# First w1 tile in two halves around the norm's transposes, and three w1 tiles for block 0 ahead of block 1's, in the even layers of a diffusion backbone step

## The chip, the cores and the metric

One Trainium2 chip, all 8 cores. The metric is the device time of the slowest core in microseconds. Each core works on 1536 tokens of its own and never talks to the others; the weights are the same on all.

## The reference, cut to what matters

```python
def run_trunk(x, cond, ...):                 # DEPTH = 4 layers, D_MODEL = 1024, D_FF = 4096
    for l in range(DEPTH):
        sh1, sc1, g1, sh2, sc2, g2 = ada_mod(cond, w_ada[l], b_ada[l])   # silu(cond) @ w + b
        h = x * (1 + sc1) + sh1
        if l % 2 == 0:
            xa, ga, ub, vb = split(h @ w_in_ab[j], 4)
            ya = lru_mixer(xa, ga, ...)      # conv of width 4, gates, a scan each way, gelu gate
            yb = sgu_mixer(ub, vb, ...)      # gelu(u) * (ws @ layer_norm(gelu(v)) + bs)
            mix = concatenate([ya, yb]) @ w_out_ab[j]
        else:
            mix = fourier_mixer(h) @ w_out_c[j]
        x = layer_norm(DEEPNORM_ALPHA * x + g1 * mix, ...)
        h = x * (1 + sc2) + sh2
        f = square(relu(h @ ffn_w1[l])) @ ffn_w2[l]
        x = layer_norm(DEEPNORM_ALPHA * x + g2 * f, ...)
```

## The kernel before

The 1536 tokens of a core are three blocks of 512 columns: blocks 0 and 1 are unit 0 (1024 tokens), block 2 is unit 1 (two prompts of 256). The stream `XS` (float32) and its modulated bf16 copy `HB` are held transposed, eight chunks of 128 channels by tokens. A matmul is 128x128 weights by 128x512 tokens; a *group* is eight of them (one per channel chunk) into one of 8 PSUM banks (`pb`). Weights come as tiles of 1024 KB into a ring of four slots (`RING`), loaded on GpSimd's queue; a load waits until the last product that reads the slot's old tile is done.

The order of work is one list of steps, made by `work_order` in Python. Every engine walks the list and issues its own part of each step; each engine is strictly in order, and semaphores tie them. `o.bank` deals out the PSUM bank that was used longest ago and notes what must have emptied it; TensorE waits for that before the first product into it. `background` is a list of generators that `drive(background, n)` advances by n pieces: the norms of finished blocks (`ln_parts`): the sums (`sum`), statistics (`lnstat`), then TensorE's transposes of the two statistics rows into PSUM (`lnrow`), then for each pair of chunks VectorE's `lnmul` and `lnsub` and ScalarE's two activations into `HB` (`lnh`). `two_steps` drives two pieces.

In an even layer unit 0 goes first through the mixer and the output projection `oproj`; then the w1 part of the MLP for blocks 0 and 1 is issued interleaved with the mixer of block 2. The generator `lru(l, 1, tiles)` is that mixer: for each of four channel quarters p the gates (`gr`, `gi`: one product each per direction on `xcb`, the bf16 copy that ScalarE casts from the convolution's result), `exp`, two scans on VectorE, `xa` and `ga` groups of w_in_ab tiles 0 and 1, `asq`, `asqrt`, `gx`, `u`. It yields "x", "c", "g", "n", "c", "i", "q", "u" in turn; `mixer_part` advances it to the next yield. Then come the spatial-gating products (`v`, `ug`, `mx`) and block 2's output projection.

`w1_stream` is the list of w1 groups for blocks 0 and 1; `more(n)` issues n of its groups, each followed by two pieces of background. A w1 tile (fq, 0 to 7) has four groups (fl) per block. A group ends in a square on ScalarE and a *hidden product* on VectorE (relu times square) which empties the bank. The first tile of a block is issued by `w1_four`: the step `w1x` runs over the eight chunks outside and the four groups inside, so that a product needs only the chunk of `HB` that it reads, and wants four banks at its start. `ada` steps are the products for the modulation vectors, 32 matmuls of 128x2 per w_ada tile.

In the trace, L944 is every matmul but the transposes (L1099), L1135 and L1138 are ScalarE's activations and copies (L1138 among them the cast to `xcb`), L1292, L1297, L1300 VectorE's helpers, L1424 the scans, L1559 the ring loads.

## Time and profile before

| | |
|---|---|
| median of 3 runs | 2163.87 us |
| the runs | 2287.33, 2163.87, 2147.09 us |
| profiled execution | 2128.06 us |
| its span on the slowest core (core 5) | 2126.5 us |
| spans of the other cores | 2112.1 to 2125.4 us |
| TensorE busy | 1944.3 us, 91%, 11280 matmuls |
| VectorE, ScalarE, GpSimd busy | 52%, 39%, 10% |
| mean load of the 16 DMA engines | 92 GB/s |

All rows are of core 5 and of the profiled execution, 2128.06 us: 1.6 us of it lie outside the span. The two even layers have the same order of work around the change; in layer 0 it lies at 216 to 389 us of the span, in layer 2 at 1235 to 1405. In a timeline a bracket behind a row is the idle time of that engine before it, and what released it. Rows of one engine in a row overlap a little, since the end of a matmul is modelled.

### The profile page before, as it was taken

How to read it: one execution, taken by the hardware profiler on the slowest of the kernel's cores; microseconds unless marked ns; L12 is line 12 of the kernel's file. 1: busy time of each engine (PE TensorE's matmuls, PEld its weight loads, DVE VectorE, ACT ScalarE, POOL GpSimd, SP SyncE). 2: the span in 40 equal slices, each digit the busy share in tenths (PEclk: the TensorE clock that was granted, in tenths of full speed). 3: DMA queues.
4: the chain of work that ended last, by engine and by line, in shares of the span. 5: the costliest groups of instructions: out<-in, count | busy, mean ns of one | idle time of the engine just before them, and what ended most of it. 6: DMA issues, size and time to landing. Idle time of an engine off the chain costs nothing.

```text
span 2126.5 us, 26750 instructions; the slowest of 8 cores (2112.1 to 2126.5 us)
## 1 busy us (share of the span) xinstructions
PE 1944.3 (91%) x11280; PEld 948.1 (45%) x11280; DVE 1111.2 (52%) x1729; ACT 837.3 (39%) x1306; POOL 202.7 (10%) x258
## 2 busy tenths in 40 slices
PE   1578789999999999999988879999999998999997
PEld 0234334445454544444444434444445454444446
DVE  0686774641257465322678777555124846632235
ACT  1774673420025443310278557343002454332013
POOL 1002001100001310000011110110000031000000
PEclk9889899999999999999999989999999999999999
DMA  8872277486562045574352426738456302423212
GB/s 178 162 127 40 43 123 133 83 133 122 117 179 65 1 74 111 114 139 80 65 107 48 82 40 114 142 73 148 80 104 173 85 1 40 71 49 60 40 42 98
DMA packets 32031, 195.88 MB, mean 92 GB/s; under 512 B 3596, under 2 KB 6180, under 8 KB 11304
## 3 DMA queue, kind: packets, MB, share of 16 engines
q0 software_dynamic: 23184, 163.85, 43.2%
q1 hardware_dynamic: 8728, 30.33, 4.2%
q8 instruction: 89, 1.46, 0.3%
q14 instruction: 30, 0.25, 0.0%
HBM read 351.64 MB, written 6.34 MB: 168 GB/s over the span
## 4 chain that ended last, share of the span: by engine, by line
PE 69%; DVE 14%; DMA 7%; ACT 7%; issue 3%; SPq 0%; POOL 0%; ACTq 0%; DVEq 0%
PE pb L944 68%; DVE XS L1292 4%; ACT BIG L1135 3%; DVE BIG L1300 2%; DMA RING<-w_ada 2%; DMA XS<-xin 2%; DVE BIG L1424 2%; DMA RING<-w_in_ab 1%; ACT BIG L1138 1%; ACT L1135 1%; DVE BIG L1292 1%; DVE XS L1300 1%; DVE RING L1300 1%; ACT HB L1135 1%; PE pb L1099 1%
## 5 line engine op out<-in xcount | busy, mean ns | idle before, releaser
L944 PE MATMUL pb<-BIG,RING 128*128 128x512 bf16 (+1 forms) x3968 | 865.9, 376 | 5.1 <-DVE BIG L1292 2.4
L944 PE MATMUL pb<-HB,RING 128*128 128x512 bf16 x3648 | 830.2, 387 | 21.3 <-DVE BIG L1300 5.1
L944 PEld LDWEIGHTS pb<-BIG,RING 128*128 128x128 bf16 x3968 | 383.3, 99 | 427.4 <-issue 17.1
L944 PEld LDWEIGHTS pb<-HB,RING 128*128 128x128 bf16 x3648 | 358.8, 100 | 464.4 <-issue 43.3
L1300 DVE SCALAR_TENSOR_TENSOR BIG<-pb,BIG 128x512 bf16<-128x512 f32 x384 | 259.7, 689 | 317.8 <-ACT BIG L1135 317.2
L1300 DVE SCALAR_TENSOR_TENSOR XS<-pb,MOD,XS 128x512 f32<-128x512 f32 (+1 forms) x196 | 143.7, 738 | 501.5 <-PE pb L944 501.5
L1135 ACT ACTIVATE BIG<-pb 128x512 bf16<-128x512 f32 (+1 forms) x432 | 249.6, 596 | 386.5 <-PE pb L944 369.8
L1135 ACT ACTIVATE HB<-XS 128x512 bf16<-128x512 f32 (+1 forms) x196 | 121.7, 622 | 636.1 <-DVE XS L1300 623.1
L1292 DVE TENSOR_TENSOR XS<-XS,pb 128x1024 f32<-128x1024 f32 (+1 forms) x200 | 230.8, 1173 | 9.6 <-PE pb L1099 6.6
L944 PE MATMUL pb<-BIG 128*128 128x512 bf16 (+4 forms) x472 | 111.9, 371 | 63.7 <-ACT BIG L1138 43.5
L1135 ACT ACTIVATE HB<-XS,B2T,G2T 128x512 bf16<-128x512 f32 x168 | 127.5, 807 | 86.5 <-DVE XS L1292 86.5
L1559 POOL DMA_DIRECT2D RING<-ffn_w x82 | 43.7, 533 | 944.8 <-PE pb L944 944.8
L1596 POOL TENSOR_TENSOR HB<-HB,XS 128x512 f32<-128x512 f32 x78 | 99.9, 1281 | 179.2 <-DVE XS L1300 177.2
L944 PEld LDWEIGHTS pb<-BIG 128*128 128x128 bf16 (+2 forms) x472 | 44.1, 101 | 116.2 <-ACT BIG L1138 50.8
L1297 DVE TENSOR_SCALAR XS<-XS,PT 128x512 f32<-128x512 f32 x168 | 85.6, 538 | 0.0
L1135 ACT ACT_TABLE_LOAD x66 | 84.7, 1283 | 2.2 <-PEq L794 1.1
L944 PE MATMUL pb<-SCB,RING 128*128 128x2 bf16 x1536 | 45.0, 163 | 43.6 <-DMA RING<-w_ada 43.6
L1135 ACT ACTIVATE BIG<-pb,SMALL 128x512 f32<-128x512 f32 x96 | 64.9, 742 | 31.6 <-DVE BIG L1416 12.6
L1292 DVE TENSOR_TENSOR BIG<-BIG 128x1024 f32<-128x1024 f32 (+2 forms) x72 | 61.4, 871 | 16.9 <-ACT BIG L1135 15.5
L944 PEld LDWEIGHTS pb<-SCB,RING 128*128 128x128 bf16 x1536 | 43.8, 96 | 51.6 <-DMA RING<-w_ada 45.8
L944 PEld LDWEIGHTS pb<-ONESB,HB 128*128 128x128 bf16 x768 | 40.9, 97 | 51.9 <-ACT HB L1135 19.9
L1559 POOL DMA_DIRECT2D RING<-w_ada x48 | 26.0, 543 | 362.9 <-PE pb L944 362.9
(80 smaller groups left out, 881.6 us busy)
## 6 DMA issues: line engine op xcount, KB each, us to landing
RING<-ffn_w POOLq DMA_DIRECT2D x82, 1024.0 KB, 8.6
RING<-w_ada POOLq DMA_DIRECT2D x48, 1024.0 KB, 12.0
RING<-w_in_ab POOLq DMA_DIRECT2D x15, 1024.0 KB, 12.3
RING<-w_out_ab POOLq DMA_DIRECT2D x8, 1024.0 KB, 11.2
BIG<-pd SPq DMA_DIRECT2D x4, 2048.0 KB, 16.5
BIG<-w_out_c SPq DMA_DIRECT2D x4, 2048.0 KB, 8.3
XS<-xin SPq DMA_DIRECT2D x8, 512.0 KB, 40.3
yout<-XS SPq DMA_DIRECT2D x8, 512.0 KB, 2.8
```

What stands on the lines that cost most here:

```text
L944: return q.run(e.matmul(out, lhsT=lhsT, rhs=rhs, start=start, stop=stop, **kw))
L1099: ins = q.run(e.transpose(banks[bk[0]][:, i * 128:(i + 1) * 128], lns(b)[:, c + i:c + i + 1].broadcast_to([128, 128]), IDENT[:]))
L1135: return q.run(e.activation(out=out, in_=in_, func=func, bias=bias, scale=scale))
L1138: return q.run(e.copy(out=out, in_=in_))
L1292: return q.run(e.tensor_tensor(out=out, in0=in0, in1=in1, op=op))
L1297: return q.run(e.tensor_scalar(out=out, in0=in0, scalar1=s1, scalar2=s2, op0=op0, op1=op1))
L1300: return q.run(e.scalar_tensor_tensor(out=out, in0=in0, scalar=scalar, in1=in1, op0=op0, op1=op1))
L1424: q.run(e.tensor_tensor_scan(out=m.ig[d][:, ::way], data0=m.ra[d][:, ::way], data1=m.mu[d][:, ::way], initial=PT[:, r:r + 1] if u == 0 els ...
L1559: q.run(e.dma_start(out=RING[:, t.slot, :], in_=w)).then_inc(*q.mark("ring%d" % t.slot, "ld", t.uid, by=16))
L1596: q.run(e.tensor_tensor(out=zsum(b), in0=zpart(dcs[0], b) if n == 1 else zsum(b), in1=zpart(dcs[n], b), op=ALU.add)).then_inc(*q.mark("acc ...
```

## The change

`w1_four` emits its `w1x` step twice, for channel chunks 0 to 3 and 4 to 7; banks and tile are waited for in the first half only. For block 0 of an even layer a callback stands between the halves (two pieces of background: block 1's `lnrow` and the first `lnmul`), and one piece of background is driven ahead of each of the four squares. In `w1_stream` the order of tiles becomes 0, 1, 2 for block 0, then 0, 1, 2 for block 1, then 3 to 7 for both. To hold three tiles, w1 tile 2 is loaded in the place where w_in_ab tile 1 was; that one is loaded when tile 0 is done with block 1. The mixer part with the first input gates and the second convolution now comes after block 1's statistics, and the numbers of groups between mixer parts change. The even layers alone have the callback and the new order; every `w1_four` has the two halves.

```diff
--- before.py
+++ after.py
@@ -235,12 +235,18 @@
         need(2 * l, b)
         o.step("w1", l, fq, b, fl, w1t[fq], o.bank("w1.hid", l, fq * 4 + fl, b))
 
-    def w1_four(l, fq, b):
+    def w1_four(l, fq, b, between=None):
+
 
         need(2 * l, b)
         bks = [o.bank("w1.hid", l, fq * 4 + fl, b) for fl in range(4)]
-        o.step("w1x", l, fq, b, w1t[fq], bks)
+        o.step("w1x", l, fq, b, w1t[fq], bks, 0)
+        if between:
+            between()
+        o.step("w1x", l, fq, b, w1t[fq], bks, 1)
         for fl in range(4):
+            if between:
+                drive(background)
             o.step("w1", l, fq, b, fl, None, bks[fl])
 
     def w2_group(l, dcs, n, b, t, late=False, pool=False, mid=None):
@@ -438,15 +444,14 @@
                 w1t[1] = o.load("ffn_w1", l, 1)
             if dc == 7:
                 o.release(wo1, "op", l, 1, 7)
-                tiles[1] = o.load("w_in_ab", j, 1)
-        mixer_part()
+                w1t[2] = o.load("ffn_w1", l, 2)
 
         def w1_stream():
-            queue = [(0, 0), (1, 0), (0, 1), (1, 1)] + [(fq, b) for fq in range(2, 8) for b in BLOCKS[0]]
+            queue = [(fq, b) for b in BLOCKS[0] for fq in range(3)] + [(fq, b) for fq in range(3, 8) for b in BLOCKS[0]]
             late = None
             for fq, b in queue:
                 if fq == 0:
-                    w1_four(l, fq, b)
+                    w1_four(l, fq, b, two_steps if b == 0 else None)
                 for fl in range(4):
                     if fq:
                         w1_group(l, fq, b, fl)
@@ -454,6 +459,8 @@
                         o.release(w1t[fq], "w1", l, fq * 4 + 3, 1)
                         if fq in (2, 4):
                             late = ada_load(l if ada_next[l] < 12 else l + 1)
+                        elif fq == 0:
+                            tiles[1] = o.load("w_in_ab", j, 1)
                         else:
                             w1t[fq + 2] = o.load("ffn_w1", l, fq + 2)
                     elif fl == 3 and b == 0 and late:
@@ -471,20 +478,21 @@
 
         need(2 * l, 0)
         two_steps()
-        more(4)
+        mixer_part()
+        more(12)
         for i in range(4):
             at, p = mixer_part()
-            more(1)
+            more(2)
         while (at, p) != ("u", 4):
             at, p = mixer_part()
-            more(2 if at == "n" else 1)
+            more({"n": 2, "c": 0, "q": 0}.get(at, 1))
         trickle(len(xq), 1)
         tu = o.load("w_in_ab", j, 2)
         for _ in gv:
             more(1)
         wo0 = o.load("w_out_ab", j, 0)
         for i, _ in enumerate(sgu_mix(l, 1, tu)):
-            more(1)
+            more(i % 2)
         wo1 = o.load("w_out_ab", j, 1)
         wout[l] = [wo0, wo1]
         for dc in oproj(l, 2):
@@ -1041,12 +1049,13 @@
                     ins = mm(banks[bk[0]][:], sv[:, kc, (dc % 4) * 128:(dc % 4 + 1) * 128], src, kc == 0, kc == KC - 1)
                 ins.then_inc(*q.mark("group_full", "op", l, b, dc))
             elif k == "w1x":
-                l, fq, b, t, bks = a
-                for bk in bks:
-                    q.bank(bk)
-                q.wait_ge("ld", t.uid)
+                l, fq, b, t, bks, half = a
+                if half == 0:
+                    for bk in bks:
+                        q.bank(bk)
+                    q.wait_ge("ld", t.uid)
                 sv = slot(t, 8)
-                for kc in range(KC):
+                for kc in range(half * 4, half * 4 + 4):
                     q.wait_ge("h", 2 * l, b, kc)
                     for fl in range(4):
                         ins = mm(banks[bks[fl][0]][:], sv[:, kc, fl * 128:(fl + 1) * 128], HB[:, kc, blk(b)], kc == 0, kc == KC - 1)
```

**TensorE, from the end of block 1's output projection to the gates of block 2's third mixer step.** `HB,RING` products of 128x512 are w1 groups of eight (with one xa or ga group of the mixer here and there), `IDENT,LNS` are block 1's norm transposes, `BIG` products are the gates (gr, gi), `ONESB,HB` and `ONES,HB` the sums of the statistics. Before:

```order
L944 MATMUL pb<-BIG 128x512 x2
L944 MATMUL pb<-ONESB,HB 128x1 x12
L944 MATMUL pb<-ONES,HB 128x1 x4
L944 MATMUL pb<-HB,RING 128x512 x32
L1099 MATMUL pb<-IDENT,LNS 128x128 x8
L944 MATMUL pb<-HB,RING 128x512 x24
L944 MATMUL pb<-BIG 128x512 x2
L944 MATMUL pb<-HB,RING 128x512 x48
L944 MATMUL pb<-BIG 128x512 x2
L944 MATMUL pb<-HB,RING 128x512 x24
L944 MATMUL pb<-BIG 128x512 x2
```

After:

```order
L952 MATMUL pb<-ONESB,HB 128x1 x16
L952 MATMUL pb<-ONES,HB 128x1 x4
L952 MATMUL pb<-BIG 128x512 x2
L952 MATMUL pb<-HB,RING 128x512 x16
L1108 MATMUL pb<-IDENT,LNS 128x128 x8
L952 MATMUL pb<-HB,RING 128x512 x128
L952 MATMUL pb<-BIG 128x512 x2
L952 MATMUL pb<-HB,RING 128x512 x40
L952 MATMUL pb<-BIG 128x512 x2
L952 MATMUL pb<-HB,RING 128x512 x24
L952 MATMUL pb<-BIG 128x512 x2
```

The two gate products now follow the sums; the transposes come after 16 products instead of 32; between them and the next gate stand 128 products instead of 24. Behind that the pairs of gates (gr) and input gates (gi) alternate: before, 48 products stood from gates to input gates and 24 from there to the next gates; now 40 and 24, and in the step after it 32, then 24 with an ada product among them (before 32 and 40).

**VectorE, around block 1's norm.** `XS<-XS,pb` are its multiplications and subtractions (lnmul, lnsub, eight in all), `BIG<-pb,BIG` the hidden products of w1 groups, `BIG<-BIG,PT` three steps of the convolution, `BIG<-BIG` the mixer's. Before:

```order
L1297 TENSOR_SCALAR BIG<-BIG,PT 128x512
L1300 SCALAR_TENSOR_TENSOR BIG<-BIG,PT 128x512 x3
L1296 TENSOR_SCALAR LNS<-pb 128x4
L1292 TENSOR_TENSOR LNS<-LNS 128x4
L1300 SCALAR_TENSOR_TENSOR LNS<-pb,LNS 128x4
L1515 RECIPROCAL LNS<-LNS 128x4
L1292 TENSOR_TENSOR LNS<-LNS 128x4
L1300 SCALAR_TENSOR_TENSOR BIG<-pb,BIG 128x512 x4
L1292 TENSOR_TENSOR XS<-XS,pb 128x2x512 x7
L1300 SCALAR_TENSOR_TENSOR BIG<-pb,BIG 128x512
L1292 TENSOR_TENSOR XS<-XS,pb 128x2x512
L1300 SCALAR_TENSOR_TENSOR BIG<-BIG 128x512 x2
```

After:

```order
L1305 TENSOR_SCALAR LNS<-pb 128x4
L1301 TENSOR_TENSOR LNS<-LNS 128x4
L1309 SCALAR_TENSOR_TENSOR LNS<-pb,LNS 128x4
L1524 RECIPROCAL LNS<-LNS 128x4
L1301 TENSOR_TENSOR LNS<-LNS 128x4
L1306 TENSOR_SCALAR BIG<-BIG,PT 128x512
L1309 SCALAR_TENSOR_TENSOR BIG<-BIG,PT 128x512 x3
L1301 TENSOR_TENSOR XS<-XS,pb 128x2x512 x2
L1309 SCALAR_TENSOR_TENSOR BIG<-pb,BIG 128x512
L1301 TENSOR_TENSOR XS<-XS,pb 128x2x512
L1309 SCALAR_TENSOR_TENSOR BIG<-pb,BIG 128x512
L1301 TENSOR_TENSOR XS<-XS,pb 128x2x512
```

The statistics (`LNS`) now come ahead of the convolution. The four hidden products of the first tile, which stood ahead of the norm's passes, now stand between them, and the other twelve of block 0 and block 1's first tile ahead of the mixer's next step.

**GpSimd, the weight loads of layer 0 from the end of block 1's output projection on.** Each waits for the last product that reads the slot's old tile. Before:

```order
L1596 TENSOR_TENSOR HB<-HB,XS 128x2x256 x4
L1559 DMA RING<-w_in_ab 128x4096
L1559 DMA RING<-ffn_w 128x4096
L1559 DMA RING<-w_ada 128x4096
L1559 DMA RING<-ffn_w 128x4096
L1559 DMA RING<-w_ada 128x4096 x2
L1559 DMA RING<-ffn_w 128x4096
L1559 DMA RING<-w_in_ab 128x4096
L1559 DMA RING<-ffn_w 128x4096
L1559 DMA RING<-w_in_ab 128x4096
L1559 DMA RING<-w_out_ab 128x4096
L1559 DMA RING<-w_ada 128x4096
```

After:

```order
L1605 TENSOR_TENSOR HB<-HB,XS 128x2x256 x4
L1568 DMA RING<-ffn_w 128x4096
L1568 DMA RING<-w_in_ab 128x4096
L1568 DMA RING<-ffn_w 128x4096
L1568 DMA RING<-w_ada 128x4096 x2
L1568 DMA RING<-ffn_w 128x4096
L1568 DMA RING<-w_ada 128x4096
L1568 DMA RING<-ffn_w 128x4096
L1568 DMA RING<-w_in_ab 128x4096 x2
L1568 DMA RING<-w_ada 128x4096
L1568 DMA RING<-w_out_ab 128x4096
```

The first load after the sums is a w1 tile instead of a w_in_ab tile, and the w_in_ab tile comes after it. Two of the w_ada tiles now follow each other ahead of a w1 tile, the two w_in_ab tiles (3 and 2) come in succession behind the next w_ada and w1 tile, and the fourth w_ada tile is ahead of the w_out_ab tile.

## Rows read from the trace of the kernel before

**Rows 1.** Span and mean granted TensorE clock of the slowest core.

```profile
core 5: 2126.5 us, clock 0.968
```

**Rows 2.** Page, part 4: shares of the chain that ended last.

```profile
PE 69%; DVE 14%; DMA 7%; ACT 7%; issue 3%; SPq 0%; POOL 0%; ACTq 0%; DVEq 0%
```

**Rows 3.** Windows, TensorE: us, PE busy (count), granted clock, DMA share, GB/s.

```profile
222.00:262.00 40.00, 30.39 (x123) 0.78 0.15 27
262.00:389.00 127.00, 120.06 (x702) 0.99 0.69 119
1242.00:1405.00 163.00, 146.79 (x818) 0.96 0.55 100
```

**Rows 4.** Timeline, TensorE, layers 0 and 2: start, us, instructions [idle before].

```profile
223.21 9.99 PE L944 MATMUL pb<-HB,RING 128*128 128x512 bf16 x32
233.03 1.04 PE L1099 MATMUL pb<-IDENT,LNS 128*128 128x128 f32 x8
...
248.86 1.03 PE L944 MATMUL pb<-BIG 128*128 128x512 bf16 x2 [9.61 <-ACT BIG L1138]
...
261.71 0.59 PE L944 MATMUL pb<-BIG 128*128 128x512 bf16 x2
...
1267.11 1.03 PE L944 MATMUL pb<-BIG 128*128 128x512 bf16 x2 [9.61 <-ACT BIG L1138]
1267.93 4.75 PE L944 MATMUL pb<-HB,RING 128*128 128x512 bf16 x16
```

**Rows 5.** Timeline, ScalarE and VectorE, block 1's norm in layer 0.

```profile
232.59 2.06 ACT L1135 ACTIVATE BIG<-pb 128x512 bf16<-128x512 f32 x4 [4.88 <-PE pb L944]
...
248.20 0.60 ACT L1138 CAST BIG<-BIG 128x512 bf16<-128x512 f32 x1
...
233.22 2.48 DVE L1300 SCALAR_TENSOR_TENSOR BIG<-pb,BIG 128x512 bf16<-128x512 f32 x4 [5.11 <-ACT BIG L1135]
235.62 8.37 DVE L1292 TENSOR_TENSOR XS<-XS,pb 128x1024 f32<-128x1024 f32 x7
```

**Rows 6.** Timeline, TensorE, mixer steps of block 2, layer 0.

```profile
267.90 0.60 PE L944 MATMUL pb<-BIG 128*128 128x512 bf16 x2 [0.41 <-ACT BIG L1138]
268.34 7.07 PE L944 MATMUL pb<-HB,RING 128*128 128x512 bf16 x32
...
285.69 0.60 PE L944 MATMUL pb<-BIG 128*128 128x512 bf16 x2 [0.21 <-ACT BIG L1138]
...
306.59 0.95 PE L944 MATMUL pb<-SCB,RING 128*128 128x2 bf16 x32 [2.95 <-DMA RING<-w_ada]
307.40 3.35 PE L944 MATMUL pb<-HB,RING 128*128 128x512 bf16 x8
```

**Rows 7.** DMA issues of 221 to 232 (KB, us to landing), then the chain.

```profile
RING<-w_in_ab POOLq DMA_DIRECT2D x1, 1024.0 KB, 9.1
...
311.86 12.35 DMA RING<-w_in_ab
```

**Rows 8.** Chain of work in a mixer step: start, us, what.

```profile
268.99 1.28 ACT L1135
...
270.28 2.12 ACT BIG L1135 x4
```

**Rows 9.** Waits of TensorE, 222 to 389: us, times, longest.

```profile
PE pb L944 <- DVE BIG L1300: 2.0, 3, 1.5
PE pb L944 <- DMA RING<-w_in_ab: 0.6, 1, 0.6
```

**Rows 10.** Timeline, TensorE, layer 1: two waits and the work behind them.

```profile
729.68 0.25 PE L944 MATMUL pb<-ONESB,HB 128*128 128x1 bf16 x4 [2.85 <-ACT HB L1135]
...
733.67 5.61 PE L944 MATMUL pb<-BIG,RING 128*128 128x512 bf16 x16
...
760.03 1.06 PE L1099 MATMUL pb<-IDENT,LNS 128*128 128x128 f32 x8 [2.58 <-DVE LNS L1292]
760.92 7.07 PE L944 MATMUL pb<-HB,RING 128*128 128x512 bf16 x32
```

## The prediction

> **What bounds the kernel now.** I read the cores first: the slowest spans 2126.5 us at a clock share of 0.968 [rows 1]. The chain that ended last is 69% TensorE [rows 2], so what counts is the time in which TensorE waits, or runs at its lower level, in the two stretches that the change rewrites. The windows give it. From the first w1 tile of layer 0 to the end of block 2's output projection TensorE lacks 40.00 - 30.39 = 9.61 us and 127.00 - 120.06 = 6.94 us, 16.55 in all; in layer 2 it lacks 163.00 - 146.79 = 16.21 [rows 3]. More than half is one wait: in both layers the gate product of the second mixer step, after 24 products of w1 tile 1 and ahead of more of them, stands 9.61 us behind ScalarE's cast (xcb) [rows 4]. The cast had its input long before. It is queued on ScalarE behind the last activation of block 1's norm, which ends where the cast begins, at 248.20 [rows 5], and that norm starts late: its transposes come after all 32 products of the first w1 tile (at 233.03 [rows 4]) and its first multiplication after that tile's four hidden products, at 235.62 [rows 5].
>
> The clock comes on top. A row of 32 products shows 7.07 us at full pace [rows 6]; the end of a row lies 0.16 us over the start of the next, so it is 6.91, 0.216 for each and 1.73 for a group of eight. After the 9.61 us wait the 50 products from 248.86 to 261.71 take 12.85 us for 10.8, and in layer 2 the first 18 (1267.11, and 16 in 4.75) take 5.6 for 3.9 [rows 4]. The granted clock of the first window is 0.78, a mix of 1.2 and 2.4 GHz [rows 3]. After a wait for a w_ada load eight products take 3.35 - 0.16 = 3.2 for 1.73 [rows 6]. So idle and slow time is 16.55 + 2.05 + 1.45 = 20.05 us in layer 0 and 16.2 + 1.7 = 17.9 in layer 2. The matmuls themselves stay the same in number; at the second block's output projection both orders have the same ones behind them. The change is worth the difference in these 38 us.
>
> **The lead-in.** The gate products (two) now stand ahead of the first w1 tile, whose 32 products took 9.82 us, 2.9 more than at full pace, hence the first 14 or so at 1.2 GHz (0.427). The transposes now stand behind 2 + 16 products instead of 32: 14 x 0.427 + 4 x 0.216 = 6.8 us, at 230.1 instead of 233.0. The statistics are ready well before, since their steps now precede the convolution on VectorE. The second half ends at 234.5. Splitting costs nothing by itself: no wait is added between halves. In the odd layers and for block 2 the halves follow each other directly.
>
> **The norm against its cover.** VectorE needs 8 passes of 1.2 us (seven take 8.37 [rows 5]), now interleaved with four hidden products (0.6 each), and ScalarE the tile's four squares (2.06 in all) between pairs of activations (1.5). Walked through from 231.0: first pass pair to 233.4; the first hidden product must await its square (234.7) and ends at 235.3; multiply to 236.5; the second hidden product waits behind two activations and ends at 237.4; subtract 238.6; third 239.2; multiply 240.4; fourth 241.4; then three passes to 245.0, last activations 246.5. TensorE has cover for this: w1 tiles 1 and 2 for block 0, 64 products, 13.8 us, up to 248.3. The third tile is there: the load that stood in its place took 9.1 us from its issue near 221 [rows 7], and TensorE comes to the tile at 234.5 + 4 x 1.73 = 241.4. But all squares of tile 1 wait on ScalarE behind the norm, and the first tile of block 1 asks for four banks at once. Four squares and hidden products take 3.1 us from the first square (232.59 to 233.22 + 2.48 [rows 5]), so the banks come at 249.6: **1.3 us** of wait where 9.6 stood. By then TensorE has done 96 products instead of 56.
>
> **The mixer steps, with less between them.** The mixer chain of block 2 starts about 10 us later: its cast stands behind the squares of block 1's first tile, 258.2. That costs nothing by itself, since two more w1 groups stand before the gate product. But from then on a mixer step has fewer groups. Before, gate to gate took 17.8 us (267.90 to 285.69) with nine groups, and ended on ScalarE's cast both times by 0.41 and 0.21 us [rows 6, 8]: table loads, roots, tanh, two scans, exp, tanh, gelu, convolution, one after another [rows 8]. With about two squares of 0.5 less in it the chain is 16.8 us. After the change the first such step has eight groups and four gate products, 13.8 + 0.9 = 14.7 us, and the second seven groups and one ada product (0.8), 13.8. So, with gates at 260.0, 276.8 and 293.7, TensorE waits **2.15 and 3.0 us**, where it waited 0.6. In the third step I take the waits for banks behind a hidden product as before, **1.2** (of the 6.94 us before, hidden products caused 2.0 [rows 9]). All are idle time, no lost matmuls.
>
> A page of the Trainium skill speaks here: "ScalarE: Activation LUTs", What ACT_TABLE_LOAD costs, gives 1.28 us for a table load plus 1.38 for a drain. The trace shows the load, 1.28, and the next activation 0.01 us behind it [rows 8]. By the page's sum the three loads of a step would put 4 us more into the chain and the waits would be 6 and 7; the trace has no room for it and decides.
>
> **The loads.** w_in_ab tile 1 is now loaded at the end of tile 0 (256.5) and used at 269.5, seven groups and four gate products on: 13 us against 9.1 to 12.35 [rows 7], no wait. The w_ada tile that cost 2.95 us before [rows 6] is now asked for after the first group of the third step, at 296.7, and used at 308.7, some 12 us, with only part of one load ahead of it; no wait. w_in_ab tile 3 gets worse: it is issued after that ada product, at 309.8, and before the v products stand five groups, 8.6 us, where seven stood (12.35 us of load, covered but for 0.6 [rows 7, 9]). With 9.1 to 12.35 us the wait is 0.5 to 3.7; I take **2.3**, since one load is under way before it. The spatial-gating part loses two fillers before the output projection; its last hidden chain then ends after TensorE by **0.7** instead of 0.3. The second w_out_ab tile has eight groups, 13.8 us, and is issued without a load directly before it: covered, 0 to 1.
>
> "DMA: Bandwidth & Descriptors" in the Trainium skill, Anatomy of one DMA, gives 2.0 us plus bytes over 436 GB/s, an estimate of 4.4 us for 1 MB, by which the v products wouldn't wait at all. The rows show 9.1 for a load alone [rows 7].
>
> **The sum.** Waits after: 1.3 + 2.15 + 3.0 + 1.2 + 2.3 + 0.7 = 10.7 us a layer, with no clock lost: the nearest row is a wait of 2.58 us (760.03), behind which 32 products ran at full pace [rows 10]. Gain: 20.05 - 10.7 = 9.4 in layer 0 and 17.9 - 10.7 = 7.2 in layer 2, together 16.6. The profiled execution took 2128.06 us, so **2111.5**. The median of the runs shown is 2163.87, 1.7% above it, the lowest 2147.09, 0.9% above: a median of such runs would be 2147 by the same ratio.
>
> **Rivals.** (1) *The waits drop the clock.* A wait of 2.85 us that ends at 729.68 was followed by 16 products in 5.61 us for 3.6 [rows 10], 2 us lost in that row and up to 4 with its neighbours; the w_ada wait lost 1.45. If both gate waits do so in both layers, 4 x 3 = 12 us go: 2123. Small waits within 30 us of each other speak for it, the row at 760.03 against. (2) *Slower than before.* The clock doesn't drop once but stays at 1.2 GHz through the mixer steps of block 2. Then a step's 13.8 us of groups become 27, longer than its 16.8 us chain; TensorE is 10.5 us later per step than the chain allows, against the forecast. Over two steps in two layers 42 us, 2111.5 + 42 = 2153. It decides from about 17 us lost, less than two such steps. For it: the chain alternates wait and work. Against: between 262 and 389 the granted clock was 0.99, with 6.94 us of waits in it [rows 3]. The Trainium skill, "TensorE: Matmul & The Clock Gate", A second HAM failure mode, tells of such a kernel, where short idles between groups of 512-column products cycling through PSUM banks let the clock swing. (3) *More than forecast.* The chain is shorter by its lighter queues than two squares, and gate waits stay at 0.6: 2 x 4.5 us more, 2102. (4) *The change doesn't do what it says.* The transposes stand behind the first half but something else holds the norm (statistics, a square), the four banks come late, and the wait is only moved: 2 x 8 us less gain, 2127. The walk above leaves little room for that.
>
> **How the numbers follow.** Forecast 0.55 (2105 to 2118: v wait 0.5 to 3.7, gate waits 1 us either way), rival 1 0.2, rival 2 0.05, rival 3 0.1, rival 4 0.1. The profiled execution's scale gives 2102 to 2127 for 0.9 of it; since the time may be that of runs like those shown, the upper end goes to 2147. Two per cent is 43 us, about what a measurement of this kernel tells from no change; only rival 2 comes near from one side, and spread of the runs adds a little to either: faster 0.03, same 0.95, slower 0.02.
>
> **What would show it.** In the new trace the block-1 transposes come right behind the first 16 products, about 3 us earlier; 128 products follow with one wait of 1 to 2 us on a hidden product; no 9.6 us wait is left; the gates of the third and fourth mixer step wait 2 to 3 us on the cast at full clock; the v products wait for w_in_ab. A granted clock under 0.9 between the second and fourth gate, or a wait above 4 us at either, would make the forecast wrong.

## The result, and the profile after

| kernel | median of its runs, us | ratio to the kernel before, with 95% interval |
|---|---|---|
| changed, first set | 2118.68 (17 runs, lowest 2114.26) | 0.9894 [0.9861, 0.9927] |
| changed, second set | 2118.26 (7 runs, lowest 2111.19) | 0.9918 [0.9887, 0.9948] |
| changed, third set | 2120.77 (5 runs, lowest 2118.80) | 0.9962 [0.9949, 0.9976] |

In the first set the kernel before had a median of 2153.61 us (lowest 2127.99). The change is faster by 0.4 to 1.1%, less than the 2% that would count as a difference. The forecast, 2111.5 for 2128.06, is a ratio of 0.9922. The median of 2118.68 is 7.2 us above the forecast: inside the range of 2102 to 2147, and just outside the 2105 to 2118 of the forecast without its rivals. Medians hold a few runs disturbed on one die, which ratios and averages below leave out, but for five milder ones of the kernel before in the first set (2146 to 2158 us; without them its ratio would be some 0.995). The sets differ by more than their intervals. The time is that of the slowest of eight cores, so I use a second measure below: the spans of all cores, averaged over the runs compared ("mean core"). By it the changed kernel lies 10.7 us (second set) and 8.2 us (third) below the kernel before (2119.9 and 2118.7).

The slowest core of the profiled execution, core 6 with 2137.8 us, owes its place to a lower clock in layer 1, behind the stretch (granted 0.81 from 650 to 700 us and 0.85 from 700 to 800, where core 0 had 1.00 and 0.91). I read core 5, the one shown of before. Its windows, TensorE alone, answer to [rows 3]:

```profile
core 5: 2102.1 us, clock 0.973
222.00:262.00 40.00, 39.12 (x179) 0.96 0.26 45
262.00:389.00 127.00, 120.30 (x707) 0.99 0.73 124
1242.00:1405.00 163.00, 154.68 (x867) 0.99 0.59 104
```

TensorE lacks 0.88 us where it lacked 9.61, then 6.70 (6.94 before), and in layer 2 8.32 instead of 16.21. The clock of the first window rose from 0.78 to 0.96. The rows of the timeline that answer to [rows 4, 6]:

```profile
220.58 5.98 PE L952 MATMUL pb<-HB,RING 128*128 128x512 bf16 x16
226.39 1.04 PE L1108 MATMUL pb<-IDENT,LNS 128*128 128x128 f32 x8
227.26 17.43 PE L952 MATMUL pb<-HB,RING 128*128 128x512 bf16 x80
245.58 10.52 PE L952 MATMUL pb<-HB,RING 128*128 128x512 bf16 x48 [0.88 <-DVE BIG L1309]
255.94 0.59 PE L952 MATMUL pb<-BIG 128*128 128x512 bf16 x2
...
272.73 0.68 PE L952 MATMUL pb<-BIG 128*128 128x512 bf16 x2 [1.95 <-ACT BIG L1147]
273.20 8.72 PE L952 MATMUL pb<-HB,RING 128*128 128x512 bf16 x32
...
289.80 0.61 PE L952 MATMUL pb<-BIG 128*128 128x512 bf16 x2 [1.46 <-ACT BIG L1147]
290.24 1.89 PE L952 MATMUL pb<-HB,RING 128*128 128x512 bf16 x8
...
297.66 1.90 PE L952 MATMUL pb<-HB,RING 128*128 128x512 bf16 x8 [0.85 <-DVE BIG L1309]
299.91 5.34 PE L952 MATMUL pb<-HB,RING 128*128 128x512 bf16 x24 [0.34 <-ACT BIG L1144]
...
316.18 1.90 PE L952 MATMUL pb<-RING,HB 128*128 128x512 bf16 x8 [1.50 <-DMA RING<-w_in_ab]
...
344.46 0.39 PE L952 MATMUL pb<-BIG,RING 128*128 128x512 bf16 x1 [0.60 <-DVE BIG L1301]
```

Read from the top: 16 products, the transposes, then 128 products with one wait of 0.88 us, and the gate product that had waited 9.61 us follows with none. The waits behind are at the gates, for banks, for w_in_ab and at the end of spatial gating. Core 3 of the same execution has one gate otherwise:

```profile
272.92 0.60 PE L952 MATMUL pb<-BIG 128*128 128x512 bf16 x2 [1.96 <-ACT BIG L1147]
273.36 7.07 PE L952 MATMUL pb<-HB,RING 128*128 128x512 bf16 x32
...
282.94 1.90 PE L952 MATMUL pb<-HB,RING 128*128 128x512 bf16 x8 [0.26 <-ACT BIG L1144]
...
289.99 0.61 PE L952 MATMUL pb<-BIG 128*128 128x512 bf16 x2 [2.62 <-ACT BIG L1147]
```

The two cores differ in the clock. Windows, first core 5, then core 3:

```profile
273.00:282.00 9.00, 9.00 (x36) 0.81 0.69 127
273.00:282.00 9.00, 9.00 (x42) 1.00 0.80 149
```

On core 5 it fell behind the wait of 1.95 us, and 32 products took 8.72 us for 7.07. Yet the next gate came 17.07 us behind the last on both cores (272.73 to 289.80, 272.92 to 289.99): ScalarE's chain sets it, and what the slow products took came off the next wait, 1.46 for 2.62, and off a wait of 0.26 for a bank. In three executions of the changed kernel the clock fell here on 15 of 24 cores in layer 0, and these two gates lie 17.06 to 17.09 us apart on all 24. TensorE's clock is free between these gates. Behind the second of them no gate follows: in layer 2 the first eight products there took 2.9 to 3.2 us for 1.9 on 16 of 24 cores, and from that gate to block 2's transposes these cores took 86.9 us on the mean, the other eight 85.4.

**Where the rest went.** To compare all cores I take one landmark, the start of the transposes of a norm, as a mean over the eight cores of one execution each: us that the changed kernel is ahead of the kernel before. Each core's time counts from its own first instruction.

| landmark (transposes), place in the kernel before | first | second | third execution |
|---|---|---|---|
| layer 0, in the second feed-forward product, near 599 | 8.5 | 7.8 | 8.8 |
| the next ones, near 624 | 4.9 | 4.2 | 4.5 |
| layer 2: gained between 1223 and 1612 | 8.5 | 7.9 | 7.2 |
| given back between 1612 and 1637 | 0.9 | 1.9 | 2.3 |

So the two stretches gain 8.4 + 7.9 = 16.2 us (means of three executions; the forecast had 9.4 + 7.2 = 16.6), and within 25 us of each one's end 3.8 + 1.7 = 5.5 us are given back. Of the first 8.4, 0.8 to 1.4 us were there at 206 us already, ahead of the change. And between 648 and 1223, in layer 1, these executions lost another 0.6 to 3.8 us, for which I have no cause; so they end 6.4 to 9.6 us ahead (near 1661), not 10.7. The timeline of core 0 shows what the 5.5 us are. Before:

```profile
602.47 7.07 PE L944 MATMUL pb<-BIG,RING 128*128 128x512 bf16 x32
611.63 0.95 PE L944 MATMUL pb<-SCB,RING 128*128 128x2 bf16 x32 [2.09 <-DMA RING<-w_ada]
612.66 11.99 PE L944 MATMUL pb<-BIG,RING 128*128 128x512 bf16 x47
```

After (second set):

```profile
593.91 7.07 PE L952 MATMUL pb<-BIG,RING 128*128 128x512 bf16 x32
605.99 1.02 PE L952 MATMUL pb<-SCB,RING 128*128 128x2 bf16 x32 [5.01 <-DMA RING<-w_ada]
607.25 11.71 PE L952 MATMUL pb<-BIG,RING 128*128 128x512 bf16 x47 [0.24 <-issue]
```

A w_ada product waited 2.09 us for its load, and waits 5.01 now. The mean of eight cores in layer 0 is 0.94 us before and 2.97, 3.15 and 3.43 after; in layer 2 0.61 before and 1.11, 1.49 and 2.00 after. The 48 products behind take 10.52 us at full pace; before, one core of eight took about 12 there in layer 0, after, five to eight of them 11.7 to 13.2. Of the DMA issues on core 0 (KB, us to landing), before:

```profile
BIG<-pd SPq DMA_DIRECT2D x2, 2048.0 KB, 17.5
RING<-w_ada POOLq DMA_DIRECT2D x1, 1024.0 KB, 17.6
```

After:

```profile
BIG<-pd SPq DMA_DIRECT2D x2, 2048.0 KB, 18.4
RING<-w_ada POOLq DMA_DIRECT2D x1, 1024.0 KB, 20.6
```

The order and the distance of the issues are the same in both kernels: the odd layer's table (`pd`) from SP, w_ada from GpSimd 1.1 us later. But the w_ada load takes 18.5 to 19.0 us on the mean core instead of 16.4.

### The profile page after: what moved, and what is told of

The parts are those of the page before. It is cut to its first block, busy times and chain, and to the rows that moved or that the text cites. A ratio compares the mean times of both kernels' runs of the same rounds, so it can differ in the third digit from the quotient of the medians.

```text
span 2137.8 us, 26552 instructions; the slowest of 8 cores (2094.1 to 2137.8 us)
## 1 busy us (share of the span) xinstructions
PE 1954.6 (91%) x11082; PEld 957.1 (45%) x11280; DVE 1111.3 (52%) x1729; ACT 837.2 (39%) x1306; POOL 202.9 (9%) x258
## 3 DMA queue, kind: packets, MB, share of 16 engines
q8 instruction: 89, 1.46, 0.3%
## 4 chain that ended last, share of the span: by engine, by line
PE 70%; DVE 13%; ACT 8%; DMA 6%; issue 3%; SPq 0%; POOL 0%; ACTq 0%; DVEq 0%
PE pb L952 69%; DVE XS L1301 4%; ACT BIG L1144 4%; DVE BIG L1309 3%; DVE BIG L1433 2%; DMA XS<-xin 2%; DMA RING<-w_ada 2%; DVE BIG L1301 1%; ACT BIG L1147 1%; ACT L1144 1%; DVE XS L1309 1%; ACT HB L1144 1%; DMA RING<-w_in_ab 1%; PE pb L1108 1%; DVE BIG L1306 1%
## 5 line engine op out<-in xcount | busy, mean ns | idle before, releaser
L952 PE MATMUL pb<-BIG 128*128 128x512 bf16 (+4 forms) x460 | 116.8, 389 | 55.8 <-ACT BIG L1147 31.7
L1144 ACT ACTIVATE BIG<-pb,SMALL 128x512 f32<-128x512 f32 x96 | 64.9, 741 | 32.2 <-DVE BIG L1425 12.8
```

What stands on the lines that cost most here:

```text
L952: return q.run(e.matmul(out, lhsT=lhsT, rhs=rhs, start=start, stop=stop, **kw))
L1144: return q.run(e.activation(out=out, in_=in_, func=func, bias=bias, scale=scale))
```

## The experiments

All kernels of one set shared the runs of the kernel before; "mean core" is against its mean core in the same set. The first four rows are one set, the next two ran beside the changed kernel's second set, the next three beside its third, and the last by itself. "w_ada product later" rests on three runs.

| kernel | median, us | ratio | mean core, us |
|---|---|---|---|
| halves only | 2129.66 | 0.9994 [0.9982, 1.0006] | -1.3 |
| tiles only | 2119.54 | 0.9959 [0.9944, 0.9973] | -6.7 |
| one more group in every step | 2116.04 | 0.9936 [0.9923, 0.9949] | -12.7 |
| one group less | 2143.88 | 1.0061 [1.0048, 1.0074] | +12.8 |
| one more ahead of one gate | 2126.76 | 0.9956 [0.9926, 0.9985] | -8.3 |
| one more ahead of two gates | 2132.41 | 0.9979 [0.9954, 1.0004] | -7.6 |
| w_ada product later | 2132.23 | 0.9926 [0.9906, 0.9946] | -15.4 |
| both of these | 2111.64 | 0.9926 [0.9912, 0.9939] | -14.8 |
| before, w_ada product later | 2126.72 | 0.9984 [0.9972, 0.9997] | -2.0 |
| table load behind w_ada | 2108.56 | 0.9903 [0.9887, 0.9919] | -17.2 |

**The halves alone.** The changed kernel with the order of tiles, the loads and the counts of before (the first lines of the edit):

```diff
-queue = [(fq, b) for b in BLOCKS[0] for fq in range(3)] + [(fq, b) for fq in range(3, 8) for b in BLOCKS[0]]
+queue = [(0, 0), (1, 0), (0, 1), (1, 1)] + [(fq, b) for fq in range(2, 8) for b in BLOCKS[0]]
...
-        more(12)
+        more(4)
...
```

> The two halves around the transposes and the statistics ahead of the convolution, but the old order of tiles (0, 1 for each block), the old loads and the old counts of groups. Theory A (the gain comes from the 64 products that stand over block 1's norm; the halves alone start the norm some 3 us earlier): the wait for the cast of the second mixer step falls from 9.6 to about 8 us, all else stays, so 1.5 to 2.5 us less a layer, 3 to 5 us in all, ratio to the kernel before about 0.998. Rival B (the early transposes are what brings it): the wait falls to 4 us or less, and at least 10 us of the time go.

Rival B was wrong, and A by more than half. On core 4:

```profile
226.74 1.04 PE L1106 MATMUL pb<-IDENT,LNS 128*128 128x128 f32 x8
227.62 8.80 PE L950 MATMUL pb<-HB,RING 128*128 128x512 bf16 x39
243.83 1.03 PE L950 MATMUL pb<-BIG 128*128 128x512 bf16 x2 [7.41 <-ACT BIG L1145]
244.65 12.98 PE L950 MATMUL pb<-HB,RING 128*128 128x512 bf16 x47
```

The norm starts earlier, and the wait falls from 9.61 to 7.41 us, but TensorE still has nothing to do beside it. Waits summed over the stretch, on the mean core, fell only from 15.1 to 14.8 us in layer 0 and from 15.4 to 13.6 in layer 2: the gates gave 2.2 in each, and in layer 0 waits for w_ada and w_out_ab grew by 1.5.

**The tiles alone.** The changed kernel with the callback taken out:

```diff
-                    w1_four(l, fq, b, two_steps if b == 0 else None)
+                    w1_four(l, fq, b)
```

> The changed kernel without the callback: the halves follow each other, the transposes come after all 32 products and the four squares. Three tiles ahead, loads and counts stay. Theory A: the norm ends 2 to 3 us later against the same cover, so the wait ahead of block 1's first tile grows from 1 us to 3.5 us, plus up to 2 us a layer if the clock falls behind it: 5 to 8 us slower than the changed kernel, still 8 to 15 us faster than before. Rival B (the early transposes bring it): nearly nothing is left of the gain.

Theory A in kind: the cover is most of the gain. Its sizes were too large: 6.7 us faster than before on the mean core for 8 to 15, and slower than the changed kernel by less than the 5 to 8. The norm starts some 3 us later (230.8 for 226.8 to 227.7 on the mean core), and on core 2 two waits for hidden products, 1.24 and 1.76 us, stand where the changed kernel has 0.88:

```profile
231.28 1.04 PE L1108 MATMUL pb<-IDENT,LNS 128*128 128x128 f32 x8
232.15 10.52 PE L952 MATMUL pb<-HB,RING 128*128 128x512 bf16 x47
243.91 3.63 PE L952 MATMUL pb<-HB,RING 128*128 128x512 bf16 x16 [1.24 <-DVE BIG L1309]
249.30 10.30 PE L952 MATMUL pb<-HB,RING 128*128 128x512 bf16 x47 [1.76 <-DVE BIG L1309]
```

The halves are worth 1.5 to 4 us on the mean core once the tiles give them cover, and 1.3 without; the changed kernel was measured in other sets, so the first figure is rough.

**More between the gates.** One more group in every mixer step, taken from the last output projection:

```diff
-            more({"n": 2, "c": 0, "q": 0}.get(at, 1))
+            more({"n": 2, "c": 0}.get(at, 1))
...
-            more(1)
+            more(1 if dc < 4 else 0)
```

> The changed kernel with one w1 group more in each of four mixer steps, ahead of the part that makes u; they are taken from the last four output projection groups of block 2, which then have none between them. Theory A (each gate wait is a chain of 16.8 us less its cover; a group adds 1.7 us of cover and 0.5 us of chain): the gate waits fall from 2.0 and 2.6 to 0.8 and 1.4 us, the wait for the third w_in_ab tile from 1.8 us to nothing, some 4 us less a layer, less up to 1 at the end of the projection: 6 to 8 us faster than the changed kernel. Rival C (the chain grows by as much as the cover, since each group puts a square and a hidden product into it): the gate waits stay, and only the 1.8 us of the load go, 3 us in all or nothing.

The gate waits go: 0.23 us and none on core 5. From gate to gate it stays 16.8 us (259.04 to 275.83), so TensorE's own work doesn't lengthen the chain, against rival C. But the time is rival C's: 2 to 4.5 us less than the changed kernel on the mean core, not 6 to 8. Part comes back in other places of the same stretch:

```profile
275.83 0.60 PE L952 MATMUL pb<-BIG 128*128 128x512 bf16 x2 [0.23 <-ACT BIG L1147]
...
286.34 8.77 PE L952 MATMUL pb<-HB,RING 128*128 128x512 bf16 x32 [1.76 <-ACT BIG L1144]
...
331.37 1.01 PE L952 MATMUL pb<-SCB,RING 128*128 128x2 bf16 x32 [3.48 <-DMA RING<-w_ada]
332.24 3.57 PE L952 MATMUL pb<-RING,HB 128*128 128x512 bf16 x8
```

A group now stands between the gates and waits for a bank, and w_ada is asked for six groups ahead of its use. On the mean of eight cores the waits of the stretch are 7.6 instead of 9.1 us in layer 0: gates 4.0 to 0.2, banks behind ScalarE 0.4 to 1.8, w_ada 0 to 2.7.

**Less between the gates.** One group instead of two in each part with a scan; the rest goes to the spatial gating.

```diff
-            more({"n": 2, "c": 0, "q": 0}.get(at, 1))
+            more({"n": 1, "c": 0, "q": 0}.get(at, 1))
...
-            more(i % 2)
+            more(1)
```

> The changed kernel with one w1 group instead of two in each of the three later steps with the scans; the groups go to the spatial-gating part. Theory A, waits are idle time only: gate waits of 3.2 and 4.5 to 5 us and one more of about 2, the w_in_ab wait 3 to 4, some 6 us more a layer, 12 us slower than the changed kernel. Rival D (TensorE falls to 1.2 GHz behind such waits and each costs 1.5 to 3 us more): 20 us or more slower than the changed kernel, thus about as slow as the kernel before, with rows of eight products of over 3 us behind the waits.

D had the size: some 25 us over the changed kernel (21 to 24 on the mean core). Its reason holds for the smaller part. Core 6:

```profile
273.88 0.61 PE L952 MATMUL pb<-BIG 128*128 128x512 bf16 x2 [3.08 <-ACT BIG L1147]
274.33 7.03 PE L952 MATMUL pb<-HB,RING 128*128 128x512 bf16 x24
...
290.35 0.61 PE L952 MATMUL pb<-BIG 128*128 128x512 bf16 x2 [3.38 <-ACT BIG L1147]
...
311.51 1.01 PE L952 MATMUL pb<-SCB,RING 128*128 128x2 bf16 x32 [5.49 <-DMA RING<-w_ada]
```

24 products took 7.03 us for 5.34. But waits alone are 19.0 us in layer 0 and 15.9 in layer 2 instead of 9.1 and 8.1, some 18 us more, and the greater part of that is loads: in layer 0 gates take 6.5, w_ada 5.1, w_in_ab 3.7, w_out_ab 1.8.

**One more group ahead of one gate, and of two.**

```diff
-            more({"n": 2, "c": 0, "q": 0}.get(at, 1))
+            more({"n": 2, "c": 0, "q": 1 if p < 2 else 0}.get(at, 1))
```

(and `p < 3` for two)

> One more w1 group ahead of the gate of the third mixer step of block 2, in both even layers; all else is the changed kernel. Theory A (the chain of a mixer step takes 16.8 us whatever TensorE does beside it, and the loads still have 8 groups of cover): the wait of 1.96 us at that gate goes to about 0.2, the 2.62 us at the next one stays between 2 and 3.5, w_in_ab's wait stays near 1.8: 1.5 to 2 us a layer, 3 to 4 us less than the changed kernel. Rival B (what the gate gives back, a later load takes, as in the variant with a group more in every step): within 1 us of the changed kernel.

> One more w1 group ahead of the gates of the third and of the fourth mixer step of block 2, in both even layers. Theory A: both gate waits fall to under 1 us (1.96 + 2.62 to about 0.2 + 0.9), and the next layer's w_ada load is still asked for 7 groups ahead of its use, 12 us, so that it costs 0 to 2 us: 3 to 8 us less than the changed kernel. Rival B (the fewer fillers behind give it back in the spatial-gating part and in the loads of w_ada and w_in_ab, as where every step had one more): the waits of loads rise by 3 us or more a layer and the time is within 2 us of the changed kernel.

The gate did as theory A said (the first wait 0.19 and 0.22 us), the time did not: both are 2.5 and 3 us worse on the mean core than the changed kernel of their set, though the intervals of the ratios overlap. With one more, on core 0:

```profile
273.25 0.60 PE L952 MATMUL pb<-BIG 128*128 128x512 bf16 x2 [0.19 <-ACT BIG L1147]
...
283.76 5.35 PE L952 MATMUL pb<-HB,RING 128*128 128x512 bf16 x23 [1.43 <-ACT BIG L1144]
291.08 0.60 PE L952 MATMUL pb<-BIG 128*128 128x512 bf16 x2 [1.97 <-ACT BIG L1147]
...
351.19 3.17 PE L952 MATMUL pb<-BIG,RING 128*128 128x512 bf16 x7 [6.94 <-DMA RING<-w_out_ab]
```

With one group moved forward a w_ada load now stands ahead of w_in_ab tile 2 in the queue, and w_out_ab comes late: 4.7 us on the mean core in layer 0. With two more it is w_ada, 3.4 us, and, on core 0, 1.22 us for VectorE behind block 2's norm. Rival B's account, in both: nothing is gained.

**The w_ada product later.** The place found above. In the changed kernel the product moves behind one more group of 32 products (the expectation says 16, which is wrong), its load stays. The next w_ada load and product move one group later with it:

```diff
-                    if n in (2, 4, 6):
+                    if n in (2, 5, 7):
                         ada_use(*late)
-                    if n in (0, 2, 4):
+                    if n in (0, 2, 5):
```

> The changed kernel, in which the last but one w_ada product in the second product of the even layers' feed-forward part stands one group of 16 products (and its norm work) later; its load is issued where it was. In all the traces the mean core gains some 8 us up to the end of the first product of layer 0 and gives some 4 of them back at this place: its wait grew from 0.94 to about 3 us on the mean of 8 cores, with 1.5 us of slow clock behind it, since the two loads of 3 MB together take 17 to 20 us instead of 14 to 17 when the cores stand within 2 us of each other (their spread was 4.4). Theory A (that wait is where the rest of the gain went): no wait there, the product row behind at full pace, the mean core some 6 us shorter than in the changed kernel (4.5 in layer 0, 2 in layer 2), ratio to before 0.989 to 0.992. Rival B (the loads that follow move with it and the wait only turns up at the next load): within 2 us of the changed kernel.

Then the changed kernel once more, the same edit on the kernel with a group more in every step, and on the kernel before; the second set had the changed kernel too.

> The changed kernel once more, on the same chip as the two variants of this set. Theory A (the gain is the 13 us between the lowest runs, 2127.99 and 2114.26): ratio to the kernel before 0.993 to 0.996, since the variant without the interleaved norm, which loses some 2 us a layer against the change, measured 0.9959. Rival B (the first interval, 0.9861 to 0.9927, is the change's true worth): ratio 0.987 to 0.992.

> The changed kernel as it is, for comparison on the same chip. Both theories: ratio 0.992 to 0.995, mean core 10 to 11 us below the kernel before.

> The same later w_ada product in the variant with one more w1 group in each mixer step of block 2 (mean core 12.7 us below the kernel before, against 10.5 of the change). Theory A: the two gains add, mean core 17 to 19 us below before, ratio 0.988 to 0.992. Rival B: within 2 us of that variant alone, ratio 0.993 to 0.994.

> The same later w_ada product in the kernel before, and nothing of the change. Theory A (the wait grew by the change, through the cores' closer step): only 0.94 and 0.61 us of wait and 0.2 to 0.4 of slow clock are there to gain, 1.5 to 2.5 us on the mean core, ratio 0.998 to 1.000. Rival B (the wait was as dear in the kernel before, by its other executions): 5 us or more, ratio 0.996 to 0.997.

The changed kernel once more gave 0.9918 and 0.9962: the first in rival B's range (0.987 to 0.992), the second above the 0.992 to 0.995 expected and 8.2 us on the mean core for 10 to 11. So the worth of the change is known to some 3 us only.

The w_ada product later is theory A: no wait on any core, full pace behind, 7 us off the mean core. The load itself took as long as before, 20.4 us on core 0. In the kernel before, the same edit is worth 2.0 us, as its theory A had it: there was little to gain, so the wait grew with the change. The difference, 7.2 - 2.0 = 5.2 us, is about the 5.5 us of the landmarks. The two gains don't add: "both" is where the later product alone is. By the landmarks the kernel with one more group everywhere was ahead by 8.1 and 7.4 us in the two stretches, no more than the change itself; it only gave back 1.8 us instead of 3.8 at the w_ada product of layer 0 and nothing in layer 2. Where that product has no wait, nothing is left of its lead. So its time didn't come from the gates, as I had taken it.

**The table load behind the w_ada load.** The load is slow either through the table load of its own core or through the other cores. Here the 2 MB load waits for one more group, and nothing else moves:

```diff
             elif k == "pd1":
                 l, = a
-                q.wait_ge("w2", l - 1, 7, 0)
+                q.wait_ge("w2", l - 1, 5, 1)
```

> The changed kernel, in which the 2 MB load of the odd layer's table (BIG<-pd), issued 1.1 us ahead of the w_ada load, waits for one more group of the second product, some 7 us later (a group is 32 products, in which the later w_ada product of the variant before was moved by one group too); the w_ada load and its product stay where they are. Theory A (the w_ada load is slow because it shares the core's DMA engines with these 2 MB): it lands in 10 to 14 us instead of 18 to 19, the wait of 3.2 us on the mean core goes to under 1, the products behind it run at full pace, and the mean core is 3 to 6 us shorter than in the changed kernel, as with the later product (2103.3). Rival B (it is slow because all 8 cores load at once, whatever the order within a core): it still takes 16 us or more, the wait stays above 2 us, and the time is within 2 us of the changed kernel (mean core 2109 to 2110.5).

DMA issues, first w_ada, then the table (core 0):

```profile
RING<-w_ada POOLq DMA_DIRECT2D x1, 1024.0 KB, 9.0
...
BIG<-pd SPq DMA_DIRECT2D x2, 2048.0 KB, 12.1
```

and TensorE at that place:

```profile
594.89 0.94 PE L952 MATMUL pb<-SCB,RING 128*128 128x2 bf16 x32
595.90 10.30 PE L952 MATMUL pb<-BIG,RING 128*128 128x512 bf16 x47
```

Theory A's outcome: the load takes 8.0 to 9.8 us and the table's 11.4 to 15.0 over the eight cores (in the changed kernel 16.6 to 20.6 and 14.7 to 18.4). No core waits at this product; at the next w_ada product the wait is 0.12 and 0.05 us on the mean core. This kernel is the fastest of the study, 0.9903 [0.9887, 0.9919]. By its landmarks the two stretches give 8.2 us each, as in the changed kernel, and nothing is given back; its 17.2 us on the mean core also hold the waits that the kernel before had at these products. This edit was not run on the kernel before; the later product was worth 2.0 us there. All cores' table loads moved, so the run shows that the order decides, and not whether the 2 MB were in the way on the core's own DMA engines or by way of another core's.

**Why the load got slower with the change.** Nothing of these 3 MB was moved. But in the kernel before, cores reached this place spread by 4.4 us (standard deviation of eight), in the changed one by 2.0 to 2.4. Over all the traces with load and product in their old places:

```
spread of the cores, us        4.4   4.1   4.0   3.9   2.6   2.4   2.3   2.1   2.0   1.8
gap of neighbours, us          8.0   5.8   6.6   6.6   4.8   2.6   3.8   2.8   1.1   3.0
mean wait for w_ada, us        0.94  1.90  2.00  1.62  1.85  2.97  2.46  3.15  3.43  2.94
```

(before, halves, one more everywhere, one more, one less, changed first, two more, changed second and third, tiles.) The kernel with one group less breaks the order of the first row: small spread, small wait. It fits the second row, the distance between the issues of this load on cores 0 and 1, 2 and 3, 4 and 5, 6 and 7, as a mean of the four pairs. Pair by pair, in the 13 executions with the table ahead of the load (52 pairs), the load takes 19.2 us on the mean where the two cores are less than 2.5 us apart, 18.0 from 2.5 to 5, 17.0 from 5 to 8 and 16.3 above 8; the correlation of gap and load is -0.95, and -0.06 for cores 0 and 2, 1 and 3, 4 and 6, 5 and 7. So all points to the load being slow by its neighbour core too, and to the change having brought neighbours closer. The latter holds beyond the traces: the spans of neighbours differ by 11 to 12 us on the mean in the kernel before, and by 5.7 to 6.9 in the changed one. The gaps count each core's time from its own first instruction, no run sets the gap by itself, and why neighbours come closer stays open.

"HBM Reference" in the Trainium skill, Specifications (TRN2), says that the two cores of a domain share its bandwidth. The rows of the pairs agree, 19.2 us close together and 16.3 far apart. "DMA: Bandwidth & Descriptors" in the Trainium skill, Issuing engines are not separate DMA queues, says that transfers from different engines run on the same 16 DMA engines and interleave. The rows agree: 9.0 and 12.1 us apart, 20.6 and 18.4 together. The second looks like the larger effect, since the load takes 16.3 us behind the table even with the neighbours far apart, and 8.0 to 9.8 ahead of it; no run separates the two.

## Why the prediction was right, and where not

**The lead-in.** Transposes behind 16 products: so, 3.8 to 4.8 us earlier on the mean core for 2.9 forecast, 0.8 to 1.4 of it there already from earlier in the program; 6.6 on core 5.

**The norm against its cover.** 1.3 us forecast, 0.88 measured, in place, and the walk was late (last activations at 242.4 instead of 246.5 on core 5), mostly by its later start.

**The mixer steps.** 2.15 and 3.0 forecast, 1.95 and 1.46 or 2.62 measured (in layer 2 always 1.95 and 2.62, in the rows read); gate to gate 17.07 for 16.8. Bank waits 1.2 forecast, 0.85 + 0.34.

**The loads of the stretch.** w_in_ab 2.3 forecast; 2.25 to 2.51 on the mean core in layer 0 (3.60 on core 6), 1.3 to 1.8 in layer 2. Spatial gating 0.7 forecast, 0.6. In all 10.7 a layer forecast and 8.8 to 9.3 measured in layer 0, 8.1 to 8.9 in layer 2.

**The clock.** It fell behind waits of 1.95 and 2.6 us on some cores and not on others, so "no clock lost" was wrong as a step. Between the two gates it cost nothing, as shown; behind the second one up to 1.5 us in layer 2 may be its price. Rival 1 had the mechanism and overrated its price. Rival 2 didn't occur: the granted clock of the windows is 0.96 to 0.99, and 0.95 on core 5 from 256 to 290 us, so the prediction's sign of under 0.9 wasn't seen. Nor did rivals 3 and 4.

**The step that failed** is the one that ended the sum: 16.6 us taken straight from the profiled time, as if nothing behind the stretch answered. The stretches gave 16.2, but 5.5 came back at the w_ada wait of the second feed-forward product, and 0.6 to 3.8 more in layer 1. The prediction never looked there, though the chain of waits of the kernel before named it (core 5):

```profile
594.87 17.48 DMA RING<-w_ada
```

It was already late there by 1.92 us. That the stretches gave what was forecast is in part luck: waits fell by 13.0 us on the mean core for the 11.4 that the sum takes from core 5, some 1 us was there ahead of the stretch, and about 2 us are left for the slow clock, put at 5.2. The forecast 0.9922 is near the second set's 0.9918, and that is luck too: there the slowest core stands 12.6 us above the mean core before and 7.5 after. On the mean core 8.2 and 10.7 us were gained for 16.6. The stretch is right in kind and nearly in size; the account of what follows it isn't.

## What to carry to other kernels

Work laid beside a wait pays, and a gap cut out of one stretch must be followed to the end of the program: look in the chain for the next load that is issued by the same work and lands just in time. A load that is needed soon shouldn't be issued 1 us behind a bigger one whose user is far off; here the order of two loads was worth 6 to 9 us in the changed kernel, nearly as much as the change. A load's time may hang on the neighbour core too: here it was longer the closer the two cores were in time. Groups moved ahead of a gate take cover from the loads behind it, so each count must be priced with the loads that it shifts.

## What the runs showed of the hardware

A clock fall behind a wait of 1.95 us (granted 0.81) cost TensorE 1.65 us in 32 products and nothing in the end, since the next gate was 17.07 us from the last either way; behind the same wait 32 products took 7.07 us, full pace, on 9 of 24 cores in layer 0 and on all 24 in layer 2. A 1 MB load from GpSimd took 8.0 to 9.8 us issued 7.9 us ahead of 2 MB from SP, and 16.6 to 20.6 issued 1.1 us behind them in the changed kernel; the 2 MB took 12.1 and 18.4 (core 0). Behind the 2 MB it took 19.2 us on the mean with the neighbour core less than 2.5 us away and 16.3 above 8 us. And two sets of the same kernel against the same base differed by 0.4% (0.9918 and 0.9962), where the intervals were 0.3 and 0.14% to either side.
